# First stage in ten units per chunk, half the squares by VectorE, bias exponentials moved into attention

**Profile.** The page is one execution under the profiler, slowest core; times in us unless marked ns, Lnnn a source line. Parts: engine busy times, 40 slices in busy tenths (PEclk is TensorE's granted clock), DMA queues, the critical chain, the costliest instruction groups (busy, mean ns, idle before and its releaser), DMA issues.

```text
span 685.7 us, 13388 instructions; the slowest of 8 cores (682.9 to 685.7 us)
## 1 busy us (share of the span) xinstructions
PE 642.6 (94%) x4408; PEld 377.3 (55%) x4408; DVE 309.7 (45%) x526; ACT 296.5 (43%) x565; POOL 171.4 (25%) x237
## 2 busy tenths in 40 slices
PE   3798799899999999999887899999999999999998
PEld 2454455455577776665554455555555555555554
DVE  2556743320002344677777657668622222222243
ACT  4478879943333333334777545655211111111100
POOL 4000020000036756442001122323312323233300
PEclk9999999999999999999999999999999999999999
DMA  8998796122212112223523243334688777553364
GB/s 195 239 252 102 110 199 100 31 32 32 40 22 33 32 32 34 30 32 75 92 32 57 38 62 63 64 63 64 101 205 190 131 156 141 110 116 67 61 187 150
DMA packets 37331, 64.70 MB, mean 94 GB/s; under 512 B 4721, under 2 KB 18993, under 8 KB 37266
## 3 DMA queue, kind: packets, MB, share of 16 engines
q0 software_dynamic: 18624, 31.79, 31.2%
q1 hardware_dynamic: 18640, 32.06, 17.8%
q10 hardware_dynamic: 2, 0.00, 0.0%
HBM read 83.45 MB, written 12.64 MB: 140 GB/s over the span
## 4 chain that ended last, share of the span: by engine, by line
PE 81%; ACT 7%; issue 5%; DMA 4%; DVE 2%; ACTq 0%; SPq 0%; DVEq 0%; POOL 0%; POOLq 0%
PE psum L1013 61%; PE psum L1080 9%; PE psum L1134 3%; PE psum L1103 3%; ACT ga L728 2%; PE psum L1162 2%; DMA gp<-x 2%; DMA ring<-wts 2%; ACT ga L753 2%; ACT arena L786 1%; PE psum L1070 1%; PE psum L1145 1%; PE psum L1061 1%; DVE ga L847 1%; ACT ga L755 1%
## 5 line engine op out<-in xcount | busy, mean ns | idle before, releaser
L1013 PE MATMUL psum<-hT,ring 128*128 128x416 bf16 x1680 | 319.9, 341 | 2.1 <-DVE hT L853 2.1
L1013 PEld LDWEIGHTS psum<-hT,ring 128*128 128x128 bf16 x1680 | 161.4, 98 | 132.2 <-issue 12.4
L637 POOL DMA_DIRECT2D ring<-wts x118 | 64.2, 546 | 284.2 <-PE psum L1013 253.7
L831 ACT ACTIVATE arena<-psum 128x416 bf16<-128x416 f32 x48 | 24.8, 517 | 130.6 <-PE psum L1013 130.6
L786 ACT ACTIVATE arena<-psum 128x1024 bf16<-128x1024 f32 (+1 forms) x66 | 65.4, 990 | 29.7 <-PE psum L1103 26.4
L978 DVE SCALAR_TENSOR_TENSOR arena<-arena,psum 128x416 f32<-128x416 bf16 x48 | 28.2, 588 | 109.7 <-PE psum L1013 109.7
L1013 PE MATMUL psum<-qm,ring 128*128 128x416 bf16 x320 | 64.1, 344 | 2.1 <-DMA ring<-wts 1.8
L1080 PE MATMUL psum<-ring,hT 128*128 128x256 bf16 (+1 forms) x544 | 65.2, 273 | 0.0
L1013 PE MATMUL psum<-gp,ring 128*128 128x416 bf16 x320 | 63.4, 341 | 0.0
L1080 PEld LDWEIGHTS psum<-ring,hT 128*128 128x128 bf16 (+1 forms) x544 | 52.7, 98 | 11.7 <-issue 1.5
L1013 PE MATMUL psum<-ga,ring 128*128 128x416 bf16 x320 | 58.5, 339 | 0.0
(11 more groups left out here) (81 smaller groups left out, 628.2 us busy)
## 6 DMA issues: line engine op xcount, KB each, us to landing
ring<-wts POOLq DMA_DIRECT2D x118, 256.0 KB, 5.1
gp<-x SPq DMA_DIRECT2D x16, 512.0 KB, 17.6
yT<-arena SPq DMA_DIRECT2D x31, 208.0 KB, 2.0
arena<-xT SPq DMA_DIRECT2D x6, 832.0 KB, 6.7
scr<-ga SPq DMA_DIRECT2D x1, 3072.0 KB, 33.4
arena<-scr SPq DMA_DIRECT2D x4, 512.0 KB, 8.0
arena<-xT SPq DMA_DIRECT2D x7, 208.0 KB, 7.5
pw_sb<-xT SPq DMA_DIRECT2D x6, 208.0 KB, 5.6
```

The costliest lines, as they stand in the source:

```text
L637: e.dma_start(out=ring[:, i % RING, :], in_=wts[STORED.index((typ, j))]).then_inc(w_in[i % RING], 16)
L831: e.activation(out=th[:, n_m % 2, w, :], in_=pb[b][:, 0:CH], func=AF.Tanh, scale=0.5).then_inc(emptied[b], 1)
L1013: ins = e.matmul(pb[b][:, 0:CH], lhsT=wb[:, kc, :], rhs=src(kc, c), start=(kc == 0), stop=(kc == 7))
```

**Timings so far.**

| | before |
|---|---|
| time, median of 3 runs | 688.62 us (lowest 687.18) |
| profiled execution, its time | 687.34 us |
| its span, slowest core | 685.7 us (cores 682.9 to 685.7) |
| TensorE busy | 642.6 us, 94% |
| VectorE busy | 309.7 us, 45% |
| ScalarE busy | 296.5 us, 43% |
| GpSimd busy | 171.4 us, 25% |
| granted TensorE clock, mean of the core | 0.998 |
| DMA moved | 64.70 MB, mean 94 GB/s |

**Reference program.**

```python
def branch_inputs(x, norm_gain, w_in, q_gain, k_gain):
    h = rmsnorm(x, norm_gain)
    z = h @ w_in
    ...
    q, k, v, ag, pu, pg, ma, mp = jnp.split(z, pts, axis=-1)
    q = rmsnorm(q.reshape(B, N, N_HEADS, HEAD_DIM), q_gain)
    k = rmsnorm(k.reshape(B, N, N_KV_HEADS, HEAD_DIM), k_gain)
    ...

def sink_attention(q, k, v, bias, sinks, mask):
    logits = jnp.einsum('...qgrd,...kgd->...grqk', qg, k) * (HEAD_DIM ** -0.5)
    logits = logits + bias                       # T5 relative position bias
    p = jnp.exp(logits - m)                      # window of two chunks and the own one
    denom = jnp.sum(p, axis=-1, keepdims=True) + jnp.exp(s - m)
    ...

def pool_branch(u, hist, start, pool_w, pool_scale):
    # trailing means over 2/4/8/16 frames minus the token, a 256x256 map per group
    ...

def merge(x, attn_o, ag, pool_o, pg, ma, mp, w_attn_br, w_pool_br, w_out):
    a = (attn_o * jax.nn.silu(ag)) @ w_attn_br
    p = (pool_o * jax.nn.silu(pg)) @ w_pool_br
    return x + (jax.nn.sigmoid(ma) * a + jax.nn.sigmoid(mp) * p) @ w_out
```

**Modification.**

- A chunk of the first stage now has ten units, k0, k1 and q0 to q7, and the stage ends after five such chunks. The weight blocks q4 to q7 get four buffers of their own.
- The square of an x tile is a step of its own ("xq"), one unit ahead of its Ln and Exp ("xa"); the odd tiles' squares are made by VectorE. The x tiles of the next chunk lie two or three units apart.
- The loads are put in another order: weights wait for the second x tile, x tiles 4 to 7 wait for weight blocks, and the pool weights and the state go behind the set-up step.
- The bias tables' detour through DRAM starts after the second chunk. Their four exponentials and the mask come at the opening of attention, each after one dense group; the tables of the sample streams follow in the fifth item.
- Merge gates are made six blocks ahead of the branch projections, not four, so the first part of attention has 24 such groups and not 16; the second has fewer.

```diff
@@ -23,9 +23,14 @@
 LATE_VALUES = range(8, 15)
 XS = 8
 
+UNITS = [("k", 0), ("k", 1)] + [("q", i) for i in range(8)]
+HELD = [("q", i, 0) for i in range(4, 8)]
+
+BY_VECTOR = {1, 3, 5, 7, 9, 11, 13, 15}
+
 GORDER = (3, 2, 1, 0)
 GATES_BESIDE = {3: 6.4, 2: 4, 1: 2, 0: 0}
-AHEAD = 4
+AHEAD = 6
 
 EARLY = 2
 
@@ -96,41 +101,45 @@
         step("v", t, banks=[turn()], blocks=[("v", 0, 0), ("v", 1, 0)])
 
     step("gain", banks=[bk.use(0), bk.use(1)])
-    step("xa", 0)
+    step("xq", 0)
+    step("xq", 1)
     for t in NEW_TILES[0]:
-        if t < 3:
-            step("xa", t + 1)
-        xb(t)
-
-
-
-    norms = {(c, n): t for c in range(NCH - 1) for n, t in enumerate(NEW_TILES[c + 1][-3:])}
-    norms[(NCH - 3, 5)] = NEW_TILES[NCH - 1][0]
-    turns = {(c + (n + 2) // 6, (n + 2) % 6): t for (c, n), t in norms.items()}
-    vals = {}
+        step("xa", t)
+        if t < 2:
+            step("xq", t + 2)
+        if t:
+            xb(t - 1)
+    xb(3)
+
+
+    n_u = len(UNITS)
+    squares, norms, turns, vals = {}, {}, {}, {}
     for c in range(NCH):
-        for n, t in zip((2, 3, 4, 5) if c == 0 else (0, 1, 5) if c < NCH - 1 else (0, 1, 2, 3), NEW_TILES[c]):
-            vals[(c, n)] = t
+        for j, t in enumerate(NEW_TILES[c + 1] if c + 1 < NCH else []):
+            u = c * n_u + (2 * j if len(NEW_TILES[c + 1]) > 3 else 3 * j)
+            squares[u] = t
+            norms[u + 1] = t
+            turns[u + 3] = t
+        for j, t in enumerate(NEW_TILES[c]):
+            if t not in LATE_VALUES:
+                vals[c * n_u + (6 + j if c == 0 else 2 + 2 * j)] = t
     for c in range(NCH):
-        for n, (typ, i) in enumerate([("k", 0), ("k", 1), ("q", 0), ("q", 1), ("q", 2), ("q", 3)]):
+        for n, (typ, i) in enumerate(UNITS):
+            u = c * n_u + n
             unit(typ, i, c)
-            if (c, n) in turns:
-                xb(turns[(c, n)])
-            if (c, n) in vals:
-                t = vals[(c, n)]
-                if t not in LATE_VALUES:
-                    values(t)
-            if (c, n) in norms:
-                step("xa", norms[(c, n)])
+            if u in turns:
+                xb(turns[u])
+            if u in vals:
+                values(vals[u])
+            if u in squares:
+                step("xq", squares[u])
+            if u in norms:
+                step("xa", norms[u])
         if c == 0:
             step("setup", banks=[bk.use(5)])
-    step("toeplitz")
-    for i in range(4, 8):
-        for c in range(NCH):
-            unit("q", i, c)
-
-            if i in (5, 6) and c in (1, 3):
-                step("bias", 2 * (i - 5) + c // 2)
+        if c == 1:
+            step("toeplitz")
+    step("states")
     flush(0)
 
 
@@ -140,8 +149,6 @@
     for i in range(8):
         for c in range(NCH):
             gate("pg", i, c)
-        if i == 0:
-            step("mask")
 
     def pool_parts():
 
@@ -213,11 +220,16 @@
     later = []
     for jb in range(8):
         later += branches_of(jb)
+        if jb == 3:
+            later.append(("early_x", ()))
         if jb + AHEAD < 8:
             later += gates_of(jb + AHEAD)
     later += [("fin", a) for a in fins[:FINS_EARLY]]
 
     def dense(kind, a):
+        if kind == "early_x":
+            step("early_x")
+            return 0
         if kind == "v":
             step("v", *a, banks=[dense_bank()], blocks=[("v", 0, 1), ("v", 1, 1)])
         elif kind == "gm1":
@@ -226,15 +238,15 @@
             step("br1", *a, banks=[dense_bank()], blocks=[(("wa", "wp")[a[2]], a[0], 0)])
         else:
             step("fin", *a, banks=[dense_bank()], blocks=[("wo", a[1], 0)])
-
-    n_one, n_two = len(first), len(later)
+        return 1
+
+    n_one, n_two = len(first), len(later) - 1
     taken = 0
 
     def fill(upto, parts):
         nonlocal taken
         while parts and taken < upto:
-            dense(*parts.pop(0))
-            taken += 1
+            taken += dense(*parts.pop(0))
 
 
     pair = [(0, bk.n[0]), (1, bk.n[1])]
@@ -251,17 +263,25 @@
     def fill_at(x):
 
         if x <= 2 * n_first:
-            fill(n_one * x / (2 * n_first), first)
+            fill(n_open + (n_one - n_open) * x / (2 * n_first), first)
         else:
 
             fill(n_one + (n_two - 4) * (x - 2 * n_first) / (2 * (len(items) - n_first)), later)
 
+    for i in (2, 3, 0, 1):
+        fill(taken + 1, first)
+        step("bias", i)
+    step("mask")
     scores(items[0], 0)
     scores(items[0], 1)
+    fill(taken + 2, first)
+    n_open = taken
     for n, item in enumerate(items):
         if n == n_first:
             fill(n_one + 1, first)
             taken = n_one
+        if n == 4:
+            step("smask")
         if n + 1 < len(items):
             scores(items[n + 1], 0)
         fill_at(2 * n + 1)
...
@@ -383,12 +403,14 @@
         hist = carve(256).rearrange("p (b s x) -> p b s x", b=8, s=2)
         invc = carve(128).rearrange("p (a b) -> p a b", a=8)
 
-        est = arena[:, AT - 3924:AT + 172].rearrange("p (i c) -> p i c", i=4)
-
-        th1 = arena[:, AT:AT + 3328].bitcast(BF16).rearrange("p (i w c) -> p i w c", i=AHEAD, w=4)
-        tt = arena[:, AT + 3328:AT + 4992].rearrange("p (i w c) -> p i w c", i=2, w=2)
-        pwf = pw_sb[:, :, :].rearrange("p a c -> p (a c)").bitcast(F32)
-        xr1 = [arena[:, AT + 4992:AT + 4992 + CH], pwf[:, 0:CH], pwf[:, CH:2 * CH], xrx[:, :], arena[:, AT + 4992 + CH:AT + 4992 + 2 * CH]]
+        est = arena[:, AT - 4096:AT].rearrange("p (i c) -> p i c", i=4)
+
+        held = arena[:, AT:AT + 2048].bitcast(BF16).rearrange("p (i c) -> p i c", i=4)
+
+        th1 = [arena[:, AT + 832 * i:AT + 832 * (i + 1)].bitcast(BF16).rearrange("p (w c) -> p w c", w=4) for i in range(AHEAD - 1)]
+        th1.append(pw_sb[:, :, :].rearrange("p a c -> p (a c)")[:, 0:4 * CH].rearrange("p (w c) -> p w c", w=4))
+        tt = arena[:, AT + 4160:AT + 5824].rearrange("p (i w c) -> p i w c", i=2, w=2)
+        xr1 = [xrx[:, :]] + [arena[:, AT + 1664 + CH * i:AT + 1664 + CH * (i + 1)] for i in range(4)]
 
         xr = arena[:, 0:6 * 4 * CH].rearrange("p (i j c) -> p i j c", i=6, j=4)
         mo = 6 * 4 * CH
...
@@ -485,6 +510,8 @@
         order, final_step = [], {}
         for si, (kind, a, banks, blocks) in enumerate(steps):
             for blk in blocks:
+                if blk in HELD:
+                    continue
                 if blk not in final_step:
                     order.append(blk)
                 final_step[blk] = si
...
@@ -563,11 +596,17 @@
             for t in range(4):
                 x_load(e, t)
             e.dma_start(out=pars[:, :], in_=par).then_inc(par_in, 16)
-            for t in range(4, XS):
-                x_load(e, t)
+            e.wait_ge(w_in[number[("k", 1, 0)]], 16)
+            x_load(e, 4)
             e.dma_start(out=tb, in_=rb).then_inc(rb_in, 16)
             e.dma_start(out=G_sb, in_=cG).then_inc(rb_in, 16)
             e.dma_start(out=invc, in_=cINV.rearrange("p (a b) -> p a b", a=8)).then_inc(inv_in, 16)
+            e.wait_ge(w_in[number[("q", 3, 0)]], 16)
+            x_load(e, 5)
+            e.wait_ge(w_held[1], 16)
+            x_load(e, 6)
+            e.wait_ge(w_held[3], 16)
+            x_load(e, 7)
             for kind, a, banks, blocks in steps:
                 if kind == "xa":
                     t, = a
@@ -585,6 +624,7 @@
                     for bq in range(2):
                         e.dma_start(out=sko[bq], in_=skr[bq]).then_inc(o_state, 16)
                         e.dma_start(out=svo[bq], in_=sv[bq, 16:128, :]).then_inc(o_state, 16)
+                elif kind == "states":
                     e.wait_ge(kf_done, 2)
                     e.dma_start(out=kn, in_=kf).then_inc(kv_sent, 16)
                     e.wait_ge(vo_done, 2)
@@ -597,7 +637,11 @@
                     e.wait_ge(po_done, 8)
                     e.wait_ge(*full(last_pool))
                     e.dma_start(out=po, in_=pout[:, :, :, :]).then_inc(po_sent, 16)
-                    for n in range(5):
+                    residual(e, 0)
+                elif kind == "early_x":
+
+                    e.wait_ge(*gone(("br1", 3, EARLY - 1, 1)))
+                    for n in range(1, 5):
                         residual(e, n)
                 elif kind == "residual":
 
@@ -640,18 +684,15 @@
             e.memset(ones_f, 1.0).then_inc(ones_done, 1)
             e.memset(vv[:, :, :, 64:65], 1.0).then_inc(ones_done, 1)
             e.memset(vst[:, :, :, 64:65], 1.0).then_inc(ones_done, 1)
-            e.memset(U[:, 0, :, 0:16], 0.0).then_inc(halo, 1)
-            for i in range(3):
-                load(i)
-
-            e.wait_ge(x_in[2], 16)
-            for i in range(3, RING):
-                load(i)
-            for j in range(2):
-                e.dma_start(out=pw_sb[:, j, :], in_=wts[STORED.index(("pw", j))]).then_inc(pw_in, 16)
-            e.dma_start(out=kTst, in_=skT).then_inc(st_in, 16)
-            for s in range(2):
```

(78 more changed lines are left out.)

**Forecast.** The first stage was taken as bound in turns by TensorE and ScalarE, afterwards paced by TensorE. Gains of 10 + 3 - 2 + 4 + 1 = 16 us (last: exponentials gone) from 688.6 gave 672.5 us, range 664 to 682.

**After the run.** New time over old: 1.013, so slower.

The changed kernel took 697.32 us against 688.76 us, a ratio of 1.013 (95% interval 1.0106 to 1.0153). The forecast was 672.5 us. The times are medians over all runs of a kernel, of which a few show one die at a lower clock; the ratios leave those out. All of the loss lies in the first stage: its last head-sum matmul starts at 134.2 to 136.4 us on the eight cores of the kernel before and at 139.6 to 145.0 us on those of the changed one. On core 7, the slowest, the rest takes 695.2 - 145.4 = 549.8 us, against 685.7 - 135.5 = 550.2 us on core 1 before.

What follows compares the result with a forecast made beforehand.

Steps and rivals of the forecast that it cites:

- ScalarE limits the old first stage, nearly full from 45 to 87.5 us: First stage: bound in turns, ScalarE nearly full from 45 to 87.5 us; unit plus norm costs it 3.13 us, TensorE's matmuls 1.58.
- TensorE sets the pace, 10 of its 12.9 idle us come back: First stage: ScalarE needs 89 us, TensorE 102 of 114.7 us, so TensorE paces; 10 of 12.9 idle us back.
- The first projection starts 3 us earlier: Start of first stage: x tiles 0 to 3 no longer share queues with 4 to 7; some 3 us gained.
- The first chunk loses 2 us to transfers: Chunk 0: ten weight blocks are needed, each slower than a unit, and later x tiles compete; 2 us taken off.
- The price of a weight block: Chunk 0: a weight block of 0.25 MB takes 1.8 us to load, longer than a unit.
- Attention gains 4 us: Attention's opening, losing 9.4 us: eight dense groups enter, four bias exponentials of 1.04 us and the mask come; net gain 4 us.
- The slower end that I named: Chunk 0: VectorE and ScalarE wait for x tiles 5 and 6, 2 us a unit; attention's opening for the mask; 704 us; slower 0.03.

**Why the prediction was wrong.**

**The main cause.** In the new plan the x tiles of the next chunk are put three units apart (two, where there are four), so that the last one's transposition stands directly ahead of the next chunk's first projection. TensorE then waits 2.14, 1.99 and 1.33 us at the heads of chunks three to five for VectorE's copy, and behind these waits its granted clock is at 0.50 (1.2 of 2.4 GHz) for up to two units. On the slowest core five projections of 2.93, 2.93, 2.98, 2.23 and 2.46 us instead of 1.57 add 5.7 us to the 5.5 us of waits. With the x tiles of the later chunks put closer, so that the last transposition comes one or two units earlier, and nothing else changed, the kernel took 689.05 us instead of 697.32, and these three chunks ran at a clock of 1.00. In the kernel before, a unit lay between the two, the waits there were at most 0.7 us, and the clock stayed at 1.00 through the first stage.

The cores of one run part the waits from the clock. All have the same three waits. Two cores show one slow projection in the stage and take 120.0 and 120.9 us for it, with TensorE busy 101.8 us as before the change and idle 18.3 and 19.0 us. The five that show slow projections behind all three waits take 122.7 to 125.2 us, busy 105.9 to 108.6 and idle 16.5 to 17.9 us; before the change the stage took 114.7 to 116.0 us, with 12.8 to 13.6 us idle. So standing alone costs some 5 us, and the clock 2 to 5 us more on the five slower cores.

**"ScalarE limits the old first stage, nearly full from 45 to 87.5 us": supported in part.** It was busy 84% of that stretch and 89% of the next, so it was the fuller where TensorE lost less. Still, TensorE waited 7.7 us for it in the stage. It was thinned out as meant: 82.9 us busy in the five chunks, where I counted 89. With four exponentials gone from the stage and the old plan kept, the stage ended 3 us earlier, where I counted 1. Eight squares on VectorE are worth 3 us: with all on ScalarE the kernel took 700.56 us.

**"TensorE sets the pace, 10 of its 12.9 idle us come back": this step failed.** I compared the busy sums of two engines, 89 and 102 us, and took the larger for the length. Nothing in that asks in which order each engine meets the work of the other. In the changed kernel TensorE is idle 16.5 us of the stage on the slowest core, more than the 12.9 us before, though no engine is full. The sums don't hold the clock either: the same matmuls keep TensorE busy 108.6 us instead of 102. Even with the heads mended the stage ends only 1.7 us earlier than before, on the mean of the cores, less than the exponentials alone gave: chunks three and four take 20.95 and 21.55 us, where ten units (10 x 1.58), the transpositions (0.45 each) and a value tile (0.87) come to some 18 us of TensorE work. What is left in the stage, beside 2.8 us at the heads, are 3.7 us in seven waits of a transposition for VectorE's scaling, and 7.1 us in six waits of a head-sum matmul for ScalarE, 4.2 of them in the first chunk, behind ScalarE's own wait for x. That a shorter chain from ScalarE's norm to the transposition would free them is an argument from these waits; no run tested it.

**"The first projection starts 3 us earlier": missed.** It starts at 19.7 to 21.5 us on the eight cores, against 19.3 to 20.9 us before.

**"The first chunk loses 2 us to transfers": mis-sized.** It takes 29.39 us, where ten units, four value tiles, three transpositions and the set-up step come to 21.5 us. Of the 7.9 us between, 2.0 are the first three projections, which take 6.73 us (and took 6.43 us before the change), and 3.3 follow from x: DMA is busy 95% of the chunk, ScalarE stands 3.3 us waiting for an x tile, TensorE 1.97 us waiting for ScalarE, and the projection behind that takes 2.93 us instead of 1.57. That x tile is one that VectorE squares: in the new step ScalarE waits for every tile's transfer before it is asked whose square it is, so this wait has no use. No run takes it out. With all x tiles requested at once, TensorE waited 8.6 us for weights instead and the kernel took 705.75 us. With six units in the first chunk, on top of the earlier transpositions, nothing was gained (689.17 against 689.05 us). The price of a weight block was right in the sum (22.7% of 130 us for 4.26 MB is again 1.8 us a block), but bytes that arrive just in time on average do not arrive in the order in which three engines stand waiting for them.

**"Attention gains 4 us": it gains none.** With attention's part of the change alone the kernel took 685.62 us, and the stretch from the end of the first stage to the end was as long as before (550.8 and 550.5 us). In the changed kernel TensorE is busy 2.45 of 5 us beside the tables of the sample streams in the fifth item, and the clock is at 0.50 in the 6 us behind it, and at 0.66 in the 5 us behind the wait for the mask. A likely reading is that the dense groups brought in fill idle time and the new waits and the clock take it away again; it was not tested apart.

**The slower end that I named** had stalls in the first chunk and at the mask. Both are in the trace, but neither made the loss: the wait at the mask is 2.3 us on the slowest core, at a place where the kernel before waited 1.9 us, and the 8.3 us came back with the first chunk's plan untouched. The chunk heads, which I had not looked at, made it.

**What to carry to other kernels.**

When a plan is stretched (more units, wider spacing), look at its seams: which producer now stands directly ahead of its consumer on the same engine. Here one or two units of distance, a change of one line, were worth 8.3 us. A sum of busy times is a lower bound; before it is used as a forecast, follow one item through every engine and compare that latency with the distance in the plan. A wait on TensorE is to be priced with what the clock does behind it, and on all cores, since the slowest counts.

**What the runs showed of the hardware.**

The granted clock fell behind waits of only 1.3 to 2.2 us, and not on all cores: behind the same wait of 2.14 or 2.15 us three cores kept the full clock and took 23.5 us from the tenth to the twentieth head-sum matmul, and five took 25.0 to 25.2 us. Such waits come with little work ahead of them: on core 7 TensorE ran only the eight transposing matmuls (0.61 us) in the 3.2 us between a head-sum matmul (to 69.84 us) and the slow projection at 73.06 us. The Trainium skill, "TensorE: Matmul & The Clock Gate" (HAM oscillation — how this bites in real kernels), tells of a loop whose every step waits for a transfer and starts with a slow clock; here it is a wait for VectorE once in a chunk, and the trace agrees in what follows it, with 2.93 us for eight matmuls that take 1.57 us otherwise. With x tiles 4 to 7 requested ahead of most weights the kernel took 8.4 us more than with them behind, for the same bytes.

With the twelve extra matmuls per chunk head in the program, every core stopped for 2.0 to 2.3 us after the sixth of eight matmuls of one and the same projection, with no semaphore to wait for. The kernel with the earlier transpositions stops in the same way for 0.5 to 1.0 us, at another place. In both, on every core, a packet of the instruction queue lies 2.0 to 2.5 us before TensorE goes on, which points to a late refill of its instructions rather than to data. Most of these packets pass without a stop, and no run moved one to see.
